# VectorE chooses the expert_v rows, weights and merges come in two halves, compared names are 16-bit integers

### What does this kernel compute?

```python
e_idx = (jnp.take_along_axis(i1, pos // P_TOPK, axis=-1) * P_KEYS
         + jnp.take_along_axis(i2, pos % P_TOPK, axis=-1))      # 8 heads x 16 experts for each token, of 16384
g = jax.nn.softmax(best, axis=-1)
u = expert_u[eb]
act = jax.nn.gelu(jnp.einsum('thkd,td->thk', u, xb).astype(jnp.float32), approximate=False)
return jnp.einsum('thk,thkd->td', (gb * act).astype(xb.dtype), expert_v[eb])
```

### What was edited?

VectorE computes `last`, `away` and `vidx` (now with a float `away` and `name` in place of the integer indices), four columns at a time, between its dots 4, 5, 8 and 9. Gelu, weights, `parts`, merging, turning, spreading out and values go in two halves of eight columns; the second half's weights stand after `routing(1)` in quad 0. `names` is stored as uint16 (as `U16` is defined), and `merged` gets a float32 tensor of its own in the same place. The declarations of constants and semaphores are left out below.

```diff
@@ -141,7 +142,9 @@
         with ExitStack() as mixing:
             gates_t = sb(mixing, "gates_t", [P, 4, KC, OWN])
         with ExitStack() as merging:
-            names = sb(merging, "names", [P, TOP * P])
+            names = sb(merging, "names", [P, TOP * P], U16)
+        with ExitStack() as merging:
+            merged_t = sb(merging, "merged_t", [P, TOP * P])
         sb(ctx, "gates_place", [P, TOP * P])
         ha_t, hm_t = heads_t[:, 0], heads_t[:, 1]
         o_t, ga_t, gm_t, ypa_t = (gates_t[:, i] for i in range(4))
...
@@ -206,7 +209,7 @@
             name = sb(late, "name", [P, QUADS, TOP])
             copies = sb(late, "copies", [P, QUADS, TOP])
             last = sb(late, "last", [P, QUADS, TOP])
-            away = sb(late, "away", [P, QUADS, TOP], U32)
+            away = sb(late, "away", [P, QUADS, TOP])
             upto = sb(late, "upto", [P, P])
             piece = sb(late, "piece", [P, TOP, PARTS], B16)
             rest = sb(late, "rest", [P, 2, TOP])
...
@@ -249,7 +252,7 @@
         qa_t = h_t
         k_rows, k_sq = sig[:, 0:KVH * DH], sig[:, KVH * DH:2 * KVH * DH]
         last_units = range(B_END * UPB - RAW, B_END * UPB)
-        merged = names[0:PARTS * OWN, :]
+        merged = merged_t[0:PARTS * OWN, :]
         free_early = [gx[:, n, :] for n in range(GX)] + [n2[:], heads_buf[:]]
         EARLY = len(free_early)
         gather_buf = free_early + [raw[:, u % RAW, :] for u in last_units] + [yx_buf[:], x2[:]]
...
@@ -405,18 +407,6 @@
             pool.affine_select(upto[:], upto[:], [[1, P]], ALU.is_ge, 0.0, base=0, channel_multiplier=-1
                                ).then_inc(upto_set, 1)
 
-            def choose(a, k):
-
-                at = slice(k, k + 4)
-                pool.wait_ge(counted, TOP * a + k + 4)
-                pool.tensor_scalar(last[:, a, at], copies[:, a, at], 1.0, None, ALU.is_equal).then_inc(v_chosen, 1)
-                pool.wait_ge(v_chosen, TOP * a // 2 + k // 2 + 1)
-                pool.tensor_scalar(away[:, a, at], last[:, a, at], -float(EXPERTS), float(EXPERTS), ALU.mult, ALU.add
-                                   ).then_inc(v_chosen, 1)
-                pool.wait_ge(v_chosen, TOP * a // 2 + k // 2 + 2)
-                pool.tensor_tensor(vidx[:, a, at], away[:, a, at], eidx[:, a, at], ALU.add).then_inc(v_ready, 1)
-                pool.wait_ge(v_ready, TOP * a // 4 + k // 4 + 1)
-
             for m, (kind, a, k) in enumerate(gather_kind):
                 if m % (TOP // 2) == 0 and kind == "u":
                     pool.wait_ge(idx_ready, 2 * a + k // (TOP // 2) + 1)
...
@@ -442,7 +432,7 @@
                     ).then_inc(gathered[m % NB], 16)
                     continue
                 if k % 4 == 0:
-                    choose(a, k)
+                    pool.wait_ge(v_ready, (TOP * a + k) // 4 + 1)
                 pool.indirect_dma_start(
                     out=gather_buf[m % NB], out_offset=None, in_=expert_v,
                     in_offset=bass.IndirectOffsetOnAxis(ap=vidx[:, a, k:k + 1], axis=0),
...
@@ -695,6 +685,25 @@
                     made += 1
                 tick(t)
 
+            def gelu(a, h):
+
+                half = slice(8 * h, 8 * h + 8)
+                act.wait_ge(dot_done, TOP * a + 8 * h + 8)
+                act.activation(act_g[:, a, half], act_u[:, a, half], ACT.Gelu, scale=rs2).then_inc(gelu_done, 1)
+
+            def spread_out(a, h):
+
+                act.wait_ge(v_ready, 4 * a + 2 * h + 2)
+                for g in range(2 * h, 2 * h + 2):
+                    act.wait_ge(merge_mm, 4 * a + g + 1)
+                    act.activation(merged[:, g * BLK:(g + 1) * BLK], PS[0:PARTS * OWN, 4 + g, :], ACT.Copy
+                                   ).then_inc(merge_sb, 1)
+                for g in range(2 * h, 2 * h + 2):
+                    act.wait_ge(merge_turned, 4 * a + g + 1)
+                    for k in range(4 * g, 4 * g + 4):
+                        act.activation(spread[:, a, k, :], PS[:, 4 + g, (k % 4) * OWN:(k % 4 + 1) * OWN], ACT.Copy,
+                                       scale=last[:, a, k:k + 1]).then_inc(spread_done, 1)
+
             for a in range(QUADS):
 
                 act.wait_ge(best_sub, a + 1)
...
@@ -705,24 +714,16 @@
                 for g in range(4):
                     act.wait_ge(name_rows, 4 * a + g + 1)
                     act.activation(names[:, g * BLK:(g + 1) * BLK], PS[:, 4 + g, :], ACT.Copy).then_inc(names_sb, 1)
-                for k in range(TOP):
-                    act.wait_ge(same_set, (2 * TOP - 1) * a + min(2 * k + 2, 2 * TOP - 1))
-                    rows_k = same[:, MASK_AT[k]:MASK_AT[k + 1]]
-                    act.activation(rows_k, rows_k, ACT.Copy, accum_out=copies[:, a, k:k + 1]).then_inc(counted, 1)
-                act.wait_ge(dot_done, TOP * (a + 1))
-                act.activation(act_g[:, a, :], act_u[:, a, :], ACT.Gelu, scale=rs2).then_inc(gelu_done, 1)
-                for g in range(5):
-                    if g < 4:
-                        act.wait_ge(merge_mm, 4 * a + g + 1)
-                        act.activation(merged[:, g * BLK:(g + 1) * BLK], PS[0:PARTS * OWN, 4 + g, :], ACT.Copy
-                                       ).then_inc(merge_sb, 1)
-                    if g == 0:
-                        act.wait_ge(v_chosen, TOP * (a + 1) // 2)
-                        continue
-                    act.wait_ge(merge_turned, 4 * a + g)
-                    for k in range(4 * g - 4, 4 * g):
-                        act.activation(spread[:, a, k, :], PS[:, 3 + g, (k % 4) * OWN:(k % 4 + 1) * OWN], ACT.Copy,
-                                       scale=last[:, a, k:k + 1]).then_inc(spread_done, 1)
+                for h in range(2):
+                    for k in range(8 * h, 8 * h + 8):
+                        act.wait_ge(same_set, (2 * TOP - 1) * a + min(2 * k + 2, 2 * TOP - 1))
+                        rows_k = same[:, MASK_AT[k]:MASK_AT[k + 1]]
+                        act.activation(rows_k, rows_k, ACT.Copy, accum_out=copies[:, a, k:k + 1]).then_inc(counted, 1)
+                    if h == 0:
+                        gelu(a, 0)
+                spread_out(a, 0)
+                gelu(a, 1)
+                spread_out(a, 1)
 
 
         @block.tensor
...
@@ -1012,9 +1013,9 @@
 
             def merge(a, g):
 
-                if g == 0:
-                    pe.wait_ge(parts_set, a + 1)
-                    pe.wait_ge(counted, TOP * (a + 1))
+                if g % 2 == 0:
+                    pe.wait_ge(parts_set, 2 * a + g // 2 + 1)
+                    pe.wait_ge(counted, TOP * a + 4 * g + 8)
                     pe.wait_ge(names_sb, 4 * (a + 1))
                 for k in range(4 * g + 4):
                     first = max(4 * g, k)
...
@@ -1049,20 +1050,15 @@
                                start=True, stop=False)
             mm.then_inc(x2_added, 1)
             for a in range(QUADS):
-                merge(a, 0)
-                merge(a, 1)
-                turn_merged(a, 0)
-                merge(a, 2)
-                turn_merged(a, 1)
-                values(a, 0)
-                merge(a, 3)
-                turn_merged(a, 2)
-                values(a, 1)
-                turn_merged(a, 3)
+                for g in (0, 2):
+                    merge(a, g)
+                    merge(a, g + 1)
+                    turn_merged(a, g)
+                    turn_merged(a, g + 1)
+                    values(a, g)
+                    values(a, g + 1)
                 if a + 1 < QUADS:
                     name_columns(a + 1)
-                values(a, 2)
-                values(a, 3)
 
 
         @block.vector
...
@@ -1426,24 +1422,35 @@
                 dve.scalar_tensor_tensor(gather_buf[m % NB], gather_buf[m % NB], 1.0, xw[:], ALU.mult, ALU.mult,
                                          accum_out=act_u[:, a, k:k + 1]).then_inc(dot_done, 1)
 
-            def weights(a):
-
-                dve.wait_ge(best_exp, a + 1)
-                step(dve.reciprocal(gsum[:, a, 1:2], gsum[:, a, 0:1]))
-                dve.wait_ge(gelu_done, a + 1)
-                step(dve.scalar_tensor_tensor(gate[:, a, 1, :], gate[:, a, 0, :], gsum[:, a, 1:2], act_g[:, a, :],
-                                              ALU.mult, ALU.mult))
-                left = gate[:, a, 1, :]
+            def weights(a, h):
+
+                half = slice(8 * h, 8 * h + 8)
+                if h == 0:
+                    dve.wait_ge(best_exp, a + 1)
+                    step(dve.reciprocal(gsum[:, a, 1:2], gsum[:, a, 0:1]))
+                dve.wait_ge(gelu_done, 2 * a + h + 1)
+                step(dve.scalar_tensor_tensor(gate[:, a, 1, half], gate[:, a, 0, half], gsum[:, a, 1:2],
+                                              act_g[:, a, half], ALU.mult, ALU.mult))
+                left = gate[:, a, 1, half]
                 for c in range(PARTS):
-                    step(dve.tensor_copy(piece[:, :, c], left))
```

(31 more changed lines are left out.)

### What did one profiled run look like?

How to read it: one execution, slowest core, us unless ns; L and a number is a source line. 1 busy time by engine, 2 the same in 40 slices (tenths; PEclk the granted TensorE clock), 3 DMA queues, 4 the chain that set the end, 5 groups by cost and what they waited for, 6 DMA issues and landing times.

```text
span 722.8 us, 8059 instructions; the slowest of 8 cores (710.9 to 722.8 us)
## 1 busy us (share of the span) xinstructions
PE 539.0 (75%) x2684; PEld 363.4 (50%) x2684; DVE 584.0 (81%) x795; ACT 464.3 (64%) x659; POOL 135.7 (19%) x106
## 2 busy tenths in 40 slices
PE   0889899999888989998869888988585009700196
PEld 0767688878656666687845444434243005300051
DVE  2899798897999999898779888888789995199800
ACT  2777977786879888887677767777556702245020
POOL 1000000010010000000000000000076886548830
PEclk9999999999999999999788989999679558955588
DMA  8999999999999999999999999999899959999993
GB/s 251 343 308 333 341 345 345 325 337 347 342 336 346 343 339 348 344 331 338 342 342 340 342 332 344 342 340 341 293 318 343 338 199 300 344 342 344 324 326 155
DMA packets 33816, 235.55 MB, mean 326 GB/s; under 512 B 4719, under 2 KB 4991, under 8 KB 5207
## 3 DMA queue, kind: packets, MB, share of 16 engines
q1 hardware_dynamic: 24352, 174.75, 70.8%
q0 software_dynamic: 9424, 60.30, 24.7%
HBM read 242.16 MB, written 0.26 MB: 335 GB/s over the span
## 4 chain that ended last, share of the span: by engine, by line
PE 33%; DVE 31%; DMA 24%; issue 7%; ACT 5%; SPq 0%; POOL 0%; DVEq 0%; POOLq 0%; ACTq 0%
DMA raw<-in_units 16%; DVE wlo L1083 12%; PE PS L759 4%; PE PS L760 4%; DVE raw L1426 4%; PE PS L769 4%; PE PS L770 3%; DMA raw<-in_expert_u,eidx 3%; DVE same L1460 3%; DMA raw<-in_expert_v,vidx 3%; ACT whi L468 3%; PE PS L1021 2%; DVE gx L1426 2%; PE PS L814 2%; PE PS L754 2%
## 5 line engine op out<-in xcount | busy, mean ns | idle before, releaser
L1083 DVE TENSOR_TENSOR wlo<-raw,whi 128x1024 fp32r<-128x1024 f32 x328 | 389.7, 1233 | 40.5 <-ACT whi L468 26.4
L468 ACT ACTIVATE whi<-raw 128x1024 fp32r<-128x1024 f32 x328 | 333.8, 1053 | 103.8 <-DMA raw<-in_units 39.7
L759 PE MATMUL PS<-whi,xt 128*128 128x512 f32 x288 | 120.7, 419 | 10.8 <-DVE wlo L1083 10.5
L760 PE MATMUL PS<-wlo,xt 128*128 128x512 f32 x288 | 114.2, 396 | 0.0
L1021 PE MATMUL PS<-same,parts 128*96 128x512 bf16 (+1 forms) x80 | 21.2, 431 | 99.8 <-DVE parts L1444 99.8
L759 PEld LDWEIGHTS PS<-whi,xt 128*128 128x128 f32 x288 | 54.8, 190 | 31.7 <-DVE wlo L1083 14.5
L1021 PEld LDWEIGHTS PS<-same,parts 128*96 128x96 bf16 x80 | 11.5, 153 | 111.7 <-DVE parts L1444 101.7
L769 PE MATMUL PS<-whi,heads_t 128*64 128x512 f32 x128 | 57.4, 448 | 4.7 <-DVE wlo L1083 4.6
L760 PEld LDWEIGHTS PS<-wlo,xt 128*128 128x128 f32 x288 | 54.8, 190 | 8.8
L711 ACT ACTIVATE same<-same 128x2048 bf16<-128x2048 bf16 (+15 forms) x32 | 35.0, 1096 | 31.4 <-DVE same L1460 31.4
L770 PE MATMUL PS<-wlo,heads_t 128*64 128x512 f32 x128 | 53.7, 419 | 0.0
(11 more groups left out here) (279 smaller groups left out, 869.6 us busy)
## 6 DMA issues: line engine op xcount, KB each, us to landing
raw<-in_units SPq DMA_DIRECT2D x164, 1024.0 KB, 13.8
xs<-in_x_seq SPq DMA_DIRECT2D x2, 1024.0 KB, 9.5
x<-in_x_own POOLq DMA_DIRECT2D x1, 256.0 KB, 7.6
raw<-in_expert_v,vidx POOLq DMA_INDIRECT x16, 15.9
out<-out_sb SPq DMA_DIRECT2D x1, 256.0 KB, 2.0
raw<-in_expert_u,eidx POOLq DMA_INDIRECT x15, 21.6
const<-in_consts SPq DMA_DIRECT2D x1, 200.0 KB, 12.1
const<-in_consts SPq DMA_DIRECT2D x1, 176.0 KB, 8.4
```

The costliest lines, as they stand in the source:

```text
L468: act.activation(whi[:, u % HI, :], raw[:, n % RAW, (u % 2) * HW:(u % 2 + 1) * HW], ACT.Copy).then_inc(hi_made, 1)
L759: pe.matmul(PS[:, b % 2, :], x, vh, start=first, stop=False)
L760: mm = pe.matmul(PS[:, b % 2, :], x, vl, start=False, stop=last)
L1083: dve.tensor_tensor(wlo[:, u % LO, :], raw[:, n % RAW, (u % 2) * HW:(u % 2 + 1) * HW], whi[:, u % HI, :].bitcast(F32), ALU.subtract).then_ ...
```

### What were the times without the change?

| what | us |
|---|---|
| median of 3 runs | 721.75 (721.16 to 723.24) |
| the profiled execution | 724.5, its slowest core spans 722.8 |
| spans of the 8 cores | 710.9 to 722.8 |
| DVE busy / PE busy / ACT busy / POOL busy | 584.0 / 539.0 / 464.3 / 135.7 |
| DMA moved by the core | 235.55 MB, mean 326 GB/s |
| of it gathers (software queue) | 60.30 MB |
| L711, counting on ACT, x32 | 35.0, mean 1.096 |
| L1021, merge on PE, x80 | 21.2 |

### What did the forecast say?

The prediction took the DMA engines as the limit late in the kernel, run dry earlier by GpSimd's delay. From 721.75 us it took 8.2 us for the hole, giving 713.5 us, with a range of 707 to 719.5.

### What happened to the run time?

New time over old: 0.9951, so close to no change.

The changed kernel takes 720.3 us (median of 18 executions; 723.76 us for the kernel before beside it, also 18). The ratio is 0.9951, with a 95% interval of 0.9935 to 0.9968: faster by 3.5 us. Forecast were 713.5 us, 8.2 us faster, and a range that ended at 719.5. The forecast had started from 721.75 us, the median of 3 executions, which is 2.0 us under the 723.76 us of the 18.

The account below looks back on a forecast made before the run.

Parts of the forecast that it names:

- What bounds the part: Last 180 us, after the weight stream: DMA engines limit late (share 1.00, 696 to 708 us); earlier GpSimd leaves them dry.
- The worth of the hole, 8.2 us: DMA shares of 0.52 and 0.80 from 576 to 600 us: filling them gives 12 x 0.48 + 12 x 0.20 = 8.2 us.
- A few engines end behind the others, and this stays: Last twelve us, DMA share 0.25: a few engines end late, so not quite all of the 8.2 us may return.
- The starting time: Whole kernel before the change: 721.75 us, from which the forecast subtracted 8.2 us.
- The first eight expert_v gathers would be queued before the expert_u data have landed: First quad: VectorE's choices come as soon as ScalarE has counted, so eight gathers are queued early; no separate size.
- The halves free buffers sooner and leave no new hole: Half of weights, merges and turned rows precede the last eight dots; second quad's expert_u gathers issue without new hole; no size.
- 16-bit compares are faster but do not limit the end: VectorE's choice: compares faster than the first one's 1.18 us, shortening VectorE, which feeds DMA but does not limit the end.
- Earlier last gathers may add a little: End of the second quad: earlier issue of the last gathers may add a little gain; no size given.
- VectorE's waits for the counts: Added on VectorE: waiting for ScalarE's counts, a few us per quad.

### Why was the prediction wrong in size and right in direction?

The main cause of the measured gain: VectorE's choice of the expert_v rows keeps the DMA engines fed. On core 0, which sets the time in most executions, their busy share from 576 to 600 us rose from 0.75 and 0.87 to 1.00 and 1.01. With the choice alone moved to VectorE the kernel took 720.95 us, 0.9953 of before, against 720.3 us and 0.9951 for the whole change.

- **What bounds the part: right.** The prediction said that the DMA engines are the limit late in the kernel and run dry in the middle because GpSimd's small operations delay the gathers. The choice alone closed that hole: with it the share on core 0 was 1.01 and 1.00 at 576 to 600 us.
- **The worth of the hole, 8.2 us: the step that failed.** It was 12 x 0.48 + 12 x 0.20 from core 5 and taken off the total in full. Measured were 3.5 us, 4.7 less. It was mis-sized twice.
  - *The core.* Core 5 was slowest in the one profiled execution; in 20 timed ones core 0 was slowest 13 times, and after the change 14 times of 15. Core 0 fetches most rows (3466 of expert_v, the others 3108 to 3262, counted as packets of 8 KB; the difference to core 5, 273 rows, is the 2.24 MB between 62.54 and 60.30 MB of the two gather queues). Its hole was 12 x 0.25 + 12 x 0.13 = 4.6 us, which accounts for 3.6 of the 4.7 us. And core 5's profiled execution was long for core 5, 722.8 us against a median of 718.7.
  - *The mean of 16 engines for the last one.* A share of 0.75 does not say that each engine is idle a quarter of the time. By the marks that each DMA engine leaves at the end of its part of a gather, the engine that was 3.4 us behind on core 0 used the hole to catch up, to 0.8 us. With the hole closed the last engine never catches up: at the last gather it is 7.8 us behind the median instead of 5.0. The median engine ends 5.2 us earlier, the last 2.4 us, and the kernel waits for the last. In the timed executions core 0's median span fell by 4.1 us and the kernel's time by 3.5, both less than the hole of 4.6. So this part is 1.1 us of the miss by the time; the 2.4 us come from one execution of each kernel.
- **"A few engines end behind the others, and this stays": seen, but not what happened.** It grew, and nothing was taken off the sum for it. The rows of duplicates are skipped, and not evenly: counted from the reference's expert numbers, by the grouping of partitions that the end marks bear out, core 0's busiest engine has 240 rows of expert_v and the median one 215. 25 rows at 0.31 us are 7.8 us, as much as the final lag after the change. That both agree to the digit is chance: the last engine was 2.5 us behind already before the first expert_v rows landed.
  - *The other cores* go the same way, more loosely: the busiest engine of core 5 has 32.5 rows more than the median one and the last gather lagged 9.1 us, on core 3 it is 13 rows and 3.2 us, and over the eight cores surplus and lag have a correlation of 0.89.
  - *Before*, the lag of the first quad was gone after the hole, so the rows of the second were left: 123 against 111, 3.7 of the 5.0 us.
  - *Even rows.* When a fixed table gave every engine 208 rows, the lag at the end fell from 4.7 to 1.4 us before and from 6.0 to 3.6 us after (means of the cores), and closing a hole of 5.7 us (mean of the cores) was worth 5.6 us by the medians, where in the real pair a hole of 5.9 us was worth 3.5. The difference of the two gains lies within their intervals, and the table gave all cores the same number of rows too, so it bears on both mis-sizings; that of the lags is the clear part.
  - *Uneven rows.* A table that gave each of two engines 12 rows more did not show the cost worked out for it, 1.9 us before the change and 3.7 after it: the kernels took 0.5 and 1.2 us more by the ratios, with overlapping intervals.
- **The starting time: 2.0 us too low.** The sum began at 721.75 us, the median of 3 executions; the 18 beside the changed kernel have 723.76. With the 4.7 us of the gain this makes up the 6.8 us between 713.5 and 720.3.
- **The first eight expert_v gathers would be queued before the expert_u data have landed: six were.** The seventh waited 7.57 us for its buffer, which a dot frees. The DMA share stayed at 1.00, so it opened no hole.
- **The halves free buffers sooner and leave no new hole: right, and worth little.** With the choice moved alone a new hole appeared at 600 to 612 us (share 0.65 on core 0), which the changed kernel does not have (0.99). The difference in time was 0.6 us, inside the intervals.
- **16-bit compares are faster but do not limit the end: right.** The compare of 1920 columns took 0.71 us instead of 1.22 on core 0. With float32 names put back the changed kernel took 721.0 us against 720.3, a difference inside the intervals.
- **Earlier last gathers may add a little: no sign of it.** On core 0 the last one was issued at 678.2 us instead of 690.5 and took 33.0 us instead of 23.0. By the end marks the last engine was late already with the last expert_u gather, by 4.2 us, so the last gather's rows stood in line behind its other rows.
- **VectorE's waits for the counts: right in size**, 2.25 us in each quad, and with no hole in the DMA share.

What stays open: how the lag of 2.5 to 4.4 us arises (means of the cores) that all kernels have at the last expert_u gather of the first quad; the table with even rows left it there, as it touches expert_v alone. Whether the lag grows as told in other executions than the profiled ones. And how much time unequal engines cost by themselves, as the intervals of the runs with fixed tables overlap.

### What carries over to other kernels?

A DMA share below 1.00 is a mean over 16 engines; what filling the gap is worth is at most what the last engine idled in it, read from the landing of the gathers and from how the share ends (steps of 1/16 are engines that end one by one). If rows are skipped or sizes differ, count the work of each engine, not only the total: a pause that lets engines come together can hide an imbalance that shows in the lag of the last engine when the pause is gone (on core 0 from 5.0 to 7.8 us here). And size a term on the core that sets the time in most executions, which one profiled execution need not show.

### What did the runs show that was not expected?

- At the end of the changed kernel on core 0 one engine alone moved 8 KB rows at 0.31 us each (27 GB/s), and each of the last four or two as well; with all 16 busy, eight rows of every engine took about 3.1 us, 0.39 us for a row (325 to 346 GB/s in all). So the last engine speeds up as the others end, and its lag costs less than its rows would at the full load.
- Small operations on GpSimd took longer beside VectorE's dots. In the kernel before, cores 0 and 5, 128x4 elements took 1.4 to 2.9 us beside them and mostly 0.19 to 0.27 us when the dots of a quad were done; the issue of a gather took mostly 1.9 to 2.3 us or 1.0 us. The times go together in the trace; no run separates the cause.
